# A decoder layer in one kernel: the first mixer tiles' inputs are loaded during the projection's last chunks

### Which function is being tuned?

```python
h = rmsnorm(x); proj = h @ w_in          # 1024 -> 2576 columns
q, k, v, r, glr, u, vs = split(proj)     # 256, 256, 512, 512, 16, 512, 512
g = log_sigmoid(glr @ w_gla_gate + b_gla_gate) / 16
o, S_new = gla(q / 8, k, v, g, S0)       # gated linear attention, chunks of 64
o = rmsnorm(o, g_gla_out) * silu(r)
s_out = gelu(u) * (tril(w_spatial) @ layernorm(gelu(vs)) + b_spatial)
x = x + rmsnorm(concat(o, s_out) @ w_out, g_mix_post)
x = x + rmsnorm(conv_ffn(rmsnorm(x)))    # up, causal conv, gelu gate, down
x = x + rmsnorm((p @ w_ple) * sigmoid(rmsnorm(x) @ w_ple_gate))
```

### What does the change do?

- In the projection the chunk of glr moves from the last to the fifth place, behind q and k. `pt_rows` keeps each chunk's place in the scratch tensor. PE's first six chunks are written out, the loop runs over the pairs from the seventh on.
- After the stores of the last chunk but two (index 18 of 0 to 20), SP waits for the stores of the chunks up to glr and for the end of the two wide passes, and then issues the nine loads `first_loads`: both gate weights, the gate bias, and `load_first` of tiles 0 and 1.
- The tiles they fill (`FirstTiles`) have places in SBUF that the projection no longer uses by then; `xh`, `xl` and `xn` of the projection and several tiles of the mixer get other places.
- SP's waits for the five store semaphores leave the projection's end. They stand in the mixer's queue, behind the position weights and the small constants, ahead of `load_second(0)`.
- The mixer's queue begins with the position weights.
- DVE's memset of `sample_v` moves from the first place behind `split_w(7)`.
- At the mixer's end the load of the first up weights moves behind three more waits.

```diff
     cols = [COL_V + P * i for i in range(4)] + [COL_VS + P * i for i in (2, 3, 0, 1)]
-    cols += [COL_QK + P * i for i in range(4)] + [COL_R + P * i for i in range(4)]
-    return cols + [COL_U + P * i for i in range(4)] + [COL_GLR]
+    cols += [COL_QK + P * i for i in range(4)] + [COL_GLR] + [COL_R + P * i for i in range(4)]
+    return cols + [COL_U + P * i for i in range(4)]
...
-        stored = [sem(f"stored{i}") for i in range(BANKS)]
+        stored = first.stored
...
-        n_chunks = len(cols)
+        n_chunks, low_rank = len(cols), wide + 4
+
+        def pt_rows(n):
+            at = 12 if n == low_rank else n - wide - (n > low_rank)
+            return slice(at * P, at * P + (2 * RANK if n == low_rank else P))
...
-            total = first_bank + (n_chunks - wide) * NBLK
-            for i in range(BANKS):
-                sp.wait_ge(stored[i], 16 * len(range(i, total, BANKS)))
+                    store(first_bank + (n - wide) * NBLK + b, pt_scratch[pt_rows(n), b * TB:(b + 1) * TB],
+                          slice(0, 2 * RANK if n == low_rank else P), TB)
+                if n == n_chunks - 3:
+
+                    for i in range(BANKS):
+                        sp.wait_ge(stored[i], stores_of(i, first_bank + (low_rank + 1 - wide) * NBLK))
+                    sp.wait_ge(summed, first_bank)
+                    with nc.allow_non_contiguous_dma(reason="a few hundred values, features on partitions"):
+                        for tile, src, arrived in first_loads:
+                            sp.dma_start(tile, src).then_inc(arrived, 16)
+
             sp.wait_ge(later_gains_in, 32)
...
-            chunk(0, 0, first_bank)
-            chunk(1, 1, first_bank + NBLK)
+            for c in range(low_rank - wide + 2):
+                chunk(c, c % 2, first_bank + c * NBLK)
             chunk_pairs = (n_chunks - wide) // 2
-            with pe.Fori(1, chunk_pairs) as i:
+            with pe.Fori((low_rank - wide + 2) // 2, chunk_pairs) as i:
...
             with nc.allow_non_contiguous_dma(reason="a few hundred values, features on partitions"):
-                for out, src in ((m.gate_w[0:RANK, :], a["w_gla_gate"][0]), (m.gate_w[RANK:2 * RANK, :], a["w_gla_gate"][0]),
-                                 (m.gate_b[:, :], a["b_gla_gate"][0].rearrange("(c p) -> p c", p=P))):
-                    sp.dma_start(out, src).then_inc(gates_in, 16)
-                load_first(0)
-                load_first(1)
                 sp.dma_start(spatial_raw[:, :, :], a["w_spatial"][0].rearrange("h t s -> t h s"))\
                     .then_inc(spatial_in, 16)
...
+            for i in range(5):
+                sp.wait_ge(first.stored[i], 16 * IN_STORES[i])
             load_second(0)
...
-                    sp.dma_start(up.raw[0][:, :, :], w_up.rearrange("(k p) n -> p k n", p=P)[:, :, 0:P])\
-                        .then_inc(up.raw_in[0], 16)
                     sp.wait_ge(gla_outs, 4 * NT)
                     sp.wait_ge(sgu_outs, NT)
                     sp.wait_ge(v_normed, 4 * NT)
+                    sp.dma_start(up.raw[0][:, :, :], w_up.rearrange("(k p) n -> p k n", p=P)[:, :, 0:P])\
+                        .then_inc(up.raw_in[0], 16)
...
-            nc.vector.memset(x.v[:, :], 0.0).then_inc(s_v_zeroed, 1)
             nc.vector.memset(scores[:, :, :, :], 0.0).then_inc(zeroed, 1)
...
             for k in range(4, KC):
                 split_w(k)
+            nc.vector.memset(x.v[:, :], 0.0).then_inc(s_v_zeroed, 1)
```

More of the change, by code:

```diff
@@ L32 @@
 EPS = 1e-6
+IN_STORES = [len(range(i, 2 * (NT + 1) + 13 * NBLK, 5)) for i in range(5)]
+BELOW_FIRST = 2 * FC * 20 + 2 * 2 * H * P
 COL_QK, COL_V, COL_R, COL_GLR = 0, 512, 1024, 1536
@@ L107, in phase_in @@
         wl = sb("wl", [P, SLOTS, KC, P], F32R)
+        xn = [sb(f"xn{i}", [P, D]) for i in range(2)]
         raws = [sb(f"raw{i}", [P, KC, P]) for i in range(2)]
@@ L432, in chunk @@
                         pe.wait_ge(evacuated, m0 + b - (BANKS - 1))
-                    if known(c) and c == n_chunks - 1 - wide:
+                    if known(c) and c == low_rank - wide:
                         for k in range(KC):
@@ L510, in token_rows, with __init__ @@
     return slice(t * P, t * P + tile_rows(t)) if known(t) else ds(t * P, P)
+class FirstTiles:
+    def __init__(self, nc, ctx):
+        sem = lambda n: ctx.enter_context(nc.semaphore(f"first_{n}"))
+        with ExitStack() as placed:
+            sb = lambda n, s: placed.enter_context(nc.sbuf_tensor(f"mix_{n}", s, F32))
+            placed.enter_context(nc.sbuf_tensor("first_below", [P, BELOW_FIRST], F32))
+            self.vs, self.qk = ([sb(f"{n}{i}", s) for i in range(2)]
+                                for n, s in (("vs", [P, HS * P]), ("qk", [P, 4, P])))
+            self.glr = [sb(f"glr{i}", [2 * RANK, P]) for i in range(2)]
+            self.gate_w, self.gate_b = sb("gate_w", [2 * RANK, H * DK]), sb("gate_b", [P, 2])
+        self.a_in, self.gates_in = [sem("a_in0"), sem("a_in1")], sem("gates_in")
+        self.stored = [sem(f"stored{i}") for i in range(5)]
 class MixerConsts:
-    def __init__(self, nc, ctx):
+    def __init__(self, nc, ctx, first):
         sb = lambda n, s, d=F32: ctx.enter_context(nc.sbuf_tensor(f"mc_{n}", s, d))
         self.average = sb("average", [P, P], F32R)
-        self.gate_w = sb("gate_w", [2 * RANK, H * DK])
-        self.gate_b = sb("gate_b", [P, 2])
+        self.gate_w, self.gate_b = first.gate_w, first.gate_b
         self.gain_out = sb("gain_out", [P, 1])
@@ L651, in phase_mix @@
         loaded, spatial_in, rows_in = sem("loaded"), sem("spatial_in"), sem("rows_in")
[L652 removed]
+        gates_in, gain_in, w_in = first.gates_in, sem("gain_in"), [sem(f"w_in{i}") for i in range(4)]
         spatial_turned, spatial_copied, spatial_cut = sem("spatial_turned"), sem("spatial_copied"), sem("spatial_cut")
@@ L2901, in build @@
         gains = ctx.enter_context(nc.sbuf_tensor("gains", [P, 3, KC], F32))
-        with nc.sbuf_tensor("xh", [P, KC, T], F32R) as xh, nc.sbuf_tensor("xl", [P, KC, T], F32R) as xl:
-            phase_in(nc, x_tiles, xh, xl, a["w_in"][0], gains,
-                     [a[g][0] for g in ("g_mix_pre", "g_ffn_pre", "g_ple_in")], pt, v_s, vs_s, ident, consts)
+        first = FirstTiles(nc, ctx)
+        pt_view = pt.rearrange("(k p) t -> p k t", p=P)
+        first_loads = [(first.gate_w[0:RANK, :], a["w_gla_gate"][0], first.gates_in),
+                       (first.gate_w[RANK:2 * RANK, :], a["w_gla_gate"][0], first.gates_in),
+                       (first.gate_b[:, :], a["b_gla_gate"][0].rearrange("(c p) -> p c", p=P), first.gates_in)]
+        for t in range(2):
+            here = ds(t * P, P)
+            first_loads += [(first.qk[t][:, :, :], pt_view[:, 0:4, here], first.a_in[t]),
+                            (first.glr[t][:, :], pt[12 * P:12 * P + 2 * RANK, here], first.a_in[t]),
+                            (first.vs[t][:, :], vs_s[here, :], first.a_in[t])]
+        phase_in(nc, x_tiles, a["w_in"][0], gains, [a[g][0] for g in ("g_mix_pre", "g_ffn_pre", "g_ple_in")], pt, v_s,
+                 vs_s, first, first_loads, ident, consts)
         x1_of = lambda t: x1[token_rows(t), :]
```

59 lines of the change are left out of this document (30 added, 29 removed).

### What did one profiled run look like?

How to read it: one execution, slowest core, us unless ns; L and a number is a source line. 1 busy time by engine, 2 the same in 40 slices (tenths; PEclk the granted TensorE clock), 3 DMA queues, 4 the chain that set the end, 5 groups by cost and what they waited for, 6 DMA issues and landing times. The chain is left out here.

```text
span 2686.5 us, 36972 instructions
## 1 busy us (share of the span) xinstructions
PE 2600.9 (97%) x13668; PEld 2337.0 (87%) x13668; DVE 1041.6 (39%) x1721; ACT 879.0 (33%) x1796; POOL 491.6 (18%) x608
## 2 busy tenths in 40 slices
PE   8999999789999899999999999999899999999998
PEld 6789999577777899999999999999688878887887
DVE  4200000277884644444444434443521243234332
ACT  4311111244553533333333333333412142233322
POOL 1100000135554111111111111110000013231222
PEclk9999999878999999999999999999999999999999
DMA  5211222354344311111111111112543475653221
GB/s 169 86 63 61 71 71 69 106 154 130 108 135 142 124 54 38 57 38 57 38 57 35 58 36 52 40 54 76 185 117 105 113 241 171 190 167 119 70 88 44
DMA packets 269570, 254.28 MB, mean 95 GB/s; under 512 B 22792, under 2 KB 229356, under 8 KB 269452
## 3 DMA queue, kind: packets, MB, share of 16 engines
q1 hardware_dynamic: 269490, 253.24, 30.8%
HBM read 176.73 MB, written 76.46 MB: 94 GB/s over the span
## 5 line engine op out<-in xcount | busy, mean ns | idle before, releaser
L2100 PE MATMUL up_acc<-xh,up_wh 128*128 128x416 f32 x1760 | 619.6, 352 | 0.0
L2100 PE MATMUL up_acc<-xl,up_wh 128*128 128x416 f32 x1760 | 616.5, 350 | 0.0
L2100 PE MATMUL up_acc<-xh,up_wl 128*128 128x416 f32 x1760 | 616.1, 350 | 0.0
L2031 DVE SCALAR_TENSOR_TENSOR up_conv<-up_up,ffn_features,up_conv 128x416 f32<-128x416 f32 (+1 forms) x440 | 284.0, 646 | 570.1 <-ACT up_conv L1953 557.9
L2100 PEld LDWEIGHTS up_acc<-xh,up_wl 128*128 128x128 f32 x1760 | 330.1, 188 | 4.2
L2100 PEld LDWEIGHTS up_acc<-xl,up_wh 128*128 128x128 f32 x1760 | 330.8, 188 | 2.8
L2100 PEld LDWEIGHTS up_acc<-xh,up_wh 128*128 128x128 f32 x1760 | 329.9, 187 | 2.9
L1947 ACT ACTIVATE up_up<-up_acc 128x416 f32<-128x416 f32 (+1 forms) x220 | 113.0, 514 | 606.5 <-PE up_acc L2100 606.5
L2633 PE MATMUL down_acc<-ple_wh,ple_sh 128*128 128x512 f32 x704 | 276.4, 393 | 15.3 <-DVE ple_wl L2455 10.6
L2633 PE MATMUL down_acc<-ple_wh,ple_sl 128*128 128x512 f32 x704 | 275.4, 391 | 0.0
L2633 PE MATMUL down_acc<-ple_wl,ple_sh 128*128 128x512 f32 x704 | 275.3, 391 | 0.0
(11 more groups left out here) (337 smaller groups left out, 4224.6 us busy)
## 6 DMA issues: line engine op xcount, KB each, us to landing
lanes<-hidden SPq DMA_DIRECT2D x31, 1408.0 KB, 7.5
hidden<-up_conv SPq DMA_DIRECT2D x110, 208.0 KB, 1.9
up_raw<-in_w_up SPq DMA_DIRECT2D x44, 512.0 KB, 3.9
proj_features<-in_outs SPq DMA_DIRECT2D x60, 208.0 KB, 1.9
up_x_area<-in_w_down SPq DMA_DIRECT2D x40, 256.0 KB, 5.8
in_raw<-in_w_in SPq DMA_DIRECT2D x17, 512.0 KB, 4.0
in_x<-in_x_prompt SPq DMA_DIRECT2D x16, 512.0 KB, 3.6
mix_ru<-proj_features SPq DMA_DIRECT2D x16, 512.0 KB, 5.3
```

The source lines that it names most:

```text
L2031: last = nc.vector.scalar_tensor_tensor(out=out, in0=x(c), in1=out, scalar=taps[:, at, c:c + 1].rearrange("p a c -> p (a c)"), op0=ALU.mul ...
L2100: last = nc.tensor.matmul(acc[b][:, 0:TB], w[kind][:, k, :], x[:, k, b * TB:(b + 1) * TB], start=(k == 0 and p == 0), stop=(k == KC - 1 an ...
```

### How long did it take before?

| | |
|---|---|
| runs | 2687.57, 2688.90, 2688.95 us |
| the profiled execution's own time | 2688.27 us |
| its span, first to last instruction | 2686.5 us |
| projection | 0 to about 513 us |
| mixer | 514.2 to about 878 us |
| up, down, last phase | to the end |
| mean granted clock of TensorE | 0.98 of full speed |

### Faster or slower?

The edit hardly moved the run time (-0.26%).

| | before | changed |
|---|---|---|
| median | 2689.03 us (12 runs, 2687.57 to 2694.92) | 2683.48 us (12 runs, 2679.69 to 2687.82) |
| ratio of the changed to the kernel before | | 0.9974, 95% interval 0.9966 to 0.9981 |
| the profiled execution's own time, its span | 2688.27, 2686.5 | 2687.82, 2686.1 |

The changed kernel is 5.5 us faster, 0.26%, and the interval of the ratio does not reach 1. Measured twice more it gave 2684.23 (ratio 0.9981, 0.9972 to 0.9991) and 2683.86 (0.9979, 0.9970 to 0.9988). Its profiled execution is the slowest of the twelve, 4.3 us over the median. A reader who compares only the two profiled spans sees 0.4 us. So the traces are compared here point by point in time, and not by their ends.

The account below looks back on a forecast made before the run. PE, busy 97% of the span, bounds the kernel, so only its waits could give much. Seam 1.2 plus DMA stream 5.3 made 6.5 us off: median 2682.4 us, 2681.7 to 2682.9 (chance 0.48), wider range 2680.0 to 2685.8.

Parts of the forecast that it names:

- rival A: Only the floor: DMA stream moves by its issue alone, weights land late, or barrier holds; 2683.1 to 2683.6 us, chance 0.17.
- Part 1: Projection's end to mixer's start: last store no longer awaited before the barrier; gain 1.2 us, bounds 0 and 1.3.
- Parts 2 and 3: In the projection: nine early loads cost 0; glr as fifth chunk costs 0, bound 0.4 us.
- Part 4: Mixer's front: position weights land in 2.7 us, transposes at +3.2 instead of +9.16, shifting compute by 5.96 us.
- The table load: Mixer's start on ACT: by the skill's drain of 1.38 us, compute shift would be 4.6 instead of 5.96 us.
- Part 5: DMA stream from `load_second(0)` to the third tile's `vs`: moves 5.3 us earlier, between 4.3 and 6.1.
- compute shift of 6.5 us: Third tile's logits: compute alone would allow 5.96 + 0.5 = 6.5 us, so it doesn't bind before the DMA stream.
- Part 6: Behind the third tile's logits: chain moves as a whole, memset swallowed (if not, 0.5 us), first up weights' load costs 0.
- signs of being wrong: PE gap behind glr, SP drain over 7 ns, 4.5 us landing, shift shrinking 545 to 610 us, longer 0.50 clock.
- B: Later wait takes back most, DVE nearly full when projections begin; gain 1.5 to 5, 2684 to 2687.4 us, chance 0.16.
- C: Stream and compute at upper ends, PE's clock kept at 1.00; gain 7.3 to 8.5, 2680.4 to 2681.6 us, chance 0.15.
- D: Clock rise shifts behind first projections, PE does 30 us of full work at half speed: 15 us lost, 2697, chance 0.04.

Follow-up runs that it names:

- x4: The changed kernel with the position weights issued behind the four constants instead of ahead of them; 2684.80 us, ratio 0.9980 to the kernel before.
- x3: The changed kernel with the three loads of convolution rows issued behind the third tile's first inputs; 2680.26 us (ratio 0.9968), repeated 2680.01 us (0.9972).
- x1: The changed kernel with the nine loads issued at the mixer's start again, seam and chunk order kept; 2688.30 us, ratio 0.9997 to the kernel before.
- x5: The changed kernel with three unread matmuls in PE's gap ahead of the averages of tile 1; 2681.57 us, ratio 0.9966 to the kernel before.
- x8: The changed kernel with convolution rows loaded later and three unread matmuls ahead of tile 1's averages; 2679.65 us (ratio 0.9963), repeated 2678.77 us (0.9961).

### Why was the prediction right, and where it was not?

The forecast was 2682.4, the measurement 2683.48: faster, as forecast, and inside the range of 2680.0 to 2685.8. It is 1.1 us above the forecast, outside the band that the forecast's own chance stood for (2681.7 to 2682.9), and inside rival A's. Point by point:

- **Part 1, the seam: right in kind, a little small.** 1.2 us forecast, 1.41 measured in each trace, which is over the upper bound of 1.3. The 0.2 us beyond the wait that is gone are not explained. The two other traces of the changed kernel start at 512.60 and 513.17, because their projections end 0.2 us earlier and 0.4 later. SP's drain at the barrier takes 7 ns with the store in flight: it was issued at 511.40, takes 1.9 us to land, and the mixer starts at 512.79, ahead of that.
- **Parts 2 and 3, at no cost: right.** PE has no gap in the chunks behind the nine loads' and glr's new places (the stretch from 290 to 510 us of the changed kernel: us, PE busy, PEclk, DMA share, GB/s), and SP's last store is issued at 511.40 as before. The later ends in other traces arise before these chunks, as said above.

```profile
290.00:510.00 220.00, 220.00 (x1168) 1.00 0.22 69
```

- **Part 4, the mixer's front: right in its time, with one size off.** Transposes at 3.18 us for a forecast of 3.2, DVE's copy at 4.33 for 4.3. The position weights took 3.0 us to land where 2.7 were forecast; PE was busy with tile 1's logits until then, so this cost nothing. By the Trainium skill ("DMA: Bandwidth & Descriptors", Anatomy of one DMA — SWDGE (gpsimd) path) a DMA has a fixed cost of about 2.0 us and its bytes at 436 GB/s, fitted on DMAs that GpSimd issues; for 256 KB that is an estimate of 2.6 us. The traces have 2.9 and 3.0 us for the same 256 KB, issued by SP as first in the mixer's queue, and 4.9 behind the constants (x4), so the estimate is near only with nothing in front.
- **The table load: no drain.** The drain of 1.38 us behind a table load (the Trainium skill, "ScalarE: Activation LUTs", What ACT_TABLE_LOAD costs) is not in this trace. The load starts at 512.79 and lasts 1.28 us, to 514.07; ACT's next operation starts at 514.09, and its input, tile 0's logits, had been ready since 513.73. The measurement decides here: 0.02 us.
- **Part 5, the DMA stream: this step failed in size.** It gave 4.1 us and not 5.3; the three traces have 4.1, 3.9 and 4.3 against the first of before, and the lower bound was 4.3. I took the stream to run on from `load_second(0)` and to move with its issue, plus the backlog that is gone. But SP must wait for tile 0's buffers before it issues the third tile's loads, so their first issue moved with the compute, by 5.98 us. Behind it the DMA engines were as busy as before: the two issues ahead of `vs` took 4.1 us instead of 3.4, so that the issue of `vs` moved by only 5.3, and `vs` then took 9.4 us instead of 8.2. The landing went by the DMA work ahead of it: 26.2 us before, 23.0 after. Run x3 shows it from the other side: with 440 KB less ahead of it, `vs` lands 20.5 us behind the start instead of 24.7. That the forecast came as near as 5.3 to the shift of the issue of `vs` is luck, since this wait is not in it.
- I had named the compute shift of 6.5 us at the logits as what would be allowed if the stream were no limit. With the limit gone (x3) it is 6.15. This part held to 0.35 us.
- **Part 6, further on: the memset was absorbed, the rest not free.** DVE's memset ran at 564.58 for 0.48 us and the averages still came 5.76 us earlier. But the clock takes and gives more than this chain. The low clock under the projection behind the averages cost 0.8 us more, and the slow step took 1.65 us more. Two things that I had named as signs of being wrong are there: the shift shrinks between 545 and 610 us, from 5.76 to 4.92, and the granted clock is at 0.50 for longer. Over the three traces of the changed kernel the lead at the up phase's start is 3.1, 6.4 and 2.6 us against the first trace of before, and at the end 0.4, 6.7 and 4.3. The load of the first up weights, moved behind three more waits, cost nothing: SP's last store of the mixer to ACT's first operation of the up phase is 3.33 us, 3.34 before.
- **The sum.** 6.5 us forecast; 1.4 and 4.1 make 5.5, and the medians give 5.5. This agreement is closer than the parts allow and is in part luck: the clock's share after 545 us is not in it, and single traces have from 0.4 to 6.7 us of lead at the end.
- **The rivals.** A's time came out (2683.1 to 2683.6), and nearly its mechanism: the stream moved by about its issue's 4.3 us. B's loss in DVE is not in the traces, but a loss by another cause is, the clock's. C's compute shift was there and was held back by `vs`. Of D's reasoning one half held: the clock falls under a busy PE, and how long it stays down moves by microseconds. It did not decide against the change; the three medians lie 5.3 to 5.9 us under the kernel before. D's price has a slip: 30 us of full-speed work at half the clock lose 30 us, and 15 is what 30 us spent at the lower clock lose.

Settled by the runs: the early loads make the gain (x1), the DMA queue binds the third tile's logits in the changed kernel (x3, x4), the low clock under the projection behind the averages can be taken away by work in PE's gap (three traces of x5 and x8). Open: what the time gains by that, what chooses the length of the slow step, what makes the phases behind the mixer differ by up to 5.8 us between traces (1803.4 to 1809.2 from the up phase's start to the end), and whether the changed kernel meets the long one more often. It had it in 2 of 3 traces, and all versions with the loads early, itself among them, in 6 of 10; the kernel before had the middle one twice. Two traces are too few.

### What carries over to other kernels?

When a full DMA queue stands between a change and the work that waits, count the DMA work ahead of the awaited transfer (share times time, not bytes) and not how much earlier its issue comes, and look first for what the issue itself waits for. Early loads only pay in full if what follows them in the same queue is ordered by who waits first: here 440 KB that nobody needed yet cost 2 us at the third tile's logits. Compare traces at common points in time from front to back and on to the end, and take a second trace before a difference near the end is blamed on the change.

### What did the runs show of the hardware that was not expected?

- The sample tile's step, with the same instructions and PE busy throughout, takes 16.3, 17.9 or 19.5 us and nothing between in 13 traces (16.26 to 16.33 in three, 17.82 to 17.91 in four, 19.48 to 19.51 in six).
- Moving the 440 KB of convolution rows out of the way brings the landing of `vs` 4.2 us forward, from 24.7 to 20.5 us behind the start. At the stretch's mean of 231 GB/s these bytes are 1.9 us. They are 20 rows of 22 KB, each into one partition, and not small pieces: of the stretch's 1482 packets under 512 B, x3's stretch up to the landing still has 1428, and 1152 belong to the constants of single elements. But there is a stretch in which the DMA engines are nearly full and move little, and it goes where the rows go, ahead of `vs` in the changed kernel and about its landing and behind it in x3 (us; PE, PEld, DVE, ACT, POOL busy; PEclk; DMA share; GB/s):

```profile
526.00:532.00 6.00, 2.97 (x33) 2.47 (x34) 5.47 (x20) 5.39 (x9) 2.38 (x4) 0.78 0.89 95
```

```profile
532.00:537.00 5.00, 4.77 (x41) 4.04 (x34) 1.30 (x5) 0.87 (x2) 1.26 (x1) 0.50 0.95 82
```

  At 95 GB/s the rows are 4.7 us, near the 4.2 that moving them gave (an estimate from this row). That it is the rows' shape that makes them slow is argued and wasn't tried.
- SP itself can be held in an issue: that of the fourth tile's `glr` took 4.1 us in the changed kernel's timeline and 0.5 in x3's. The busy share of the DMA engines doesn't tell the two apart (by microsecond it is 0.72 to 1.14 from 529 to 533 us in the first, and 1.32 from 531 to 532 in the second), so what holds SP stays open:

```profile
529.93 4.11 SPq L759 DMA_DIRECT2D mix_glr<-proj_features  x1
```

```profile
531.12 0.50 SPq L759 DMA_DIRECT2D mix_glr<-proj_features  x1
```
